# A streaming encoder layer: the depthwise convolution taken at two steps instead of one per attention batch

## The diff under test

Each piece of 512 frames does two steps in each batch instead of one, so that a chunk lies in four batches instead of eight, and the pieces start at batches 6, 26, 46, 66 and 87 instead of 6, 38, 70, 102 and 139. The numbers of the layer norms, and of the loads of x and of the output weights, follow from these. What the convolution computes, its matmuls, its copies and the other work's batch numbers are as they were.

```diff
-    RATE = [1, 1, 1, 1, 4]
-    C0 = [6, 38, 70, 102, 139]
+    RATE = [2, 2, 2, 2, 4]
+    C0 = [6, 26, 46, 66, 87]

     def conv_end(j, c):
         return C0[j] + (8 * (c + 1) - 1) // RATE[j]
```

## The program it belongs to

```python
u = u_a * sigmoid(u_g);  q, k = rmsnorm per head;  logf = log_sigmoid(f + b_f)
# group A, 512 channels
y = depthwise_causal_conv(u_hist, conv_w, width=31) + conv_b
y = layernorm over channels(y) * ln_g + ln_b;  conv_out = silu(y)
# group B, 8 heads of 64
s = q @ k.T / 8 + cum_q - cum_k;  attn = softmax(causal(s)) @ v
x = x + g1 * (concat(conv_out, attn) @ w_out)
h = rmsnorm(x, norm2_g) * (1 + sc2) + sh2
x = x + g2 * ((silu(h @ w_gate) * (h @ w_up)) @ w_down)
```

## Baseline

| part of the span | PE busy | ACT busy | granted PE clock |
|---|---|---|---|
| 100 to 300 us, projections | 168.2 of 200 | 121.5 | 0.93, then 0.90 |
| 300 to 600 us, attention and convolution | 225.6 of 300 | 187.9 | 0.74 to 0.94 |
| 800 to 1187 us, feed-forward | 380.8 of 387 | 41.2 | 1.00 |

### One profiled run, no edit

The page is one execution under the profiler, slowest core; times in us unless marked ns, Lnnn a source line. Parts: engine busy times, 40 slices in busy tenths (PEclk is TensorE's granted clock), DMA queues, the critical chain, the costliest instruction groups (busy, mean ns, idle before and its releaser), DMA issues.

```text
span 1186.2 us, 20728 instructions; the slowest of 8 cores (1181.2 to 1186.2 us)
## 1 busy us (share of the span) xinstructions
PE 983.8 (83%) x7279; PEld 499.5 (42%) x7400; DVE 429.5 (36%) x786; ACT 442.0 (37%) x779; POOL 191.3 (16%) x278
## 2 busy tenths in 40 slices
PE   0137879798588687877689888999999999999998
PEld 0113434345344343433345564444444444444453
DVE  2685565654232424344425653112112212111111
ACT  2106666665345667575824553111111111100000
POOL 2304445424422222221100000000000000000000
PEclk9988989898699797988779999999999999999999
DMA  9951221101947574651297120196222110333311
GB/s 285 246 100 54 90 72 72 63 37 74 82 111 137 112 150 100 127 82 28 51 225 303 72 81 1 36 161 115 49 43 42 37 36 1 104 120 124 124 55 62
DMA packets 55253, 114.51 MB, mean 97 GB/s; under 512 B 20976, under 2 KB 29680, under 8 KB 51568
## 3 DMA queue, kind: packets, MB, share of 16 engines
q0 software_dynamic: 8208, 41.55, 20.3%
q1 hardware_dynamic: 46368, 67.43, 18.5%
q10 hardware_dynamic: 576, 4.19, 1.1%
HBM read 118.78 MB, written 26.33 MB: 122 GB/s over the span
## 4 chain that ended last, share of the span: by engine, by line
PE 59%; ACT 15%; DVE 11%; issue 9%; DMA 2%; POOL 1%; SPq 1%; ACTq 1%; DVEq 0%; POOLq 0%
PE ps L1128 58%; DVE arena L793 2%; DVE arena L829 2%; ACT arena L609 2%; DVE arena L917 2%; ACT arena L705 2%; ACT arena L645 1%; ACT arena L591 1%; ACT arena L738 1%; DMA arena<-xt 1%; ACT arena L741 1%; ACT arena L654 1%; SPq L360 1%; ACT arena L629 1%; DMA arena<-arena 1%
## 5 line engine op out<-in xcount | busy, mean ns | idle before, releaser
L1128 PE MATMUL ps<-arena 128*128 128x512 bf16 (+9 forms) x6943 | 963.3, 308 | 181.9 <-ACT arena L705 39.7
L1128 PEld LDWEIGHTS ps<-arena 128*128 128x128 bf16 (+3 forms) x7064 | 479.7, 105 | 658.6 <-issue 309.1
L705 ACT ACTIVATE arena<-ps 128x1024 bf16<-128x1024 f32 (+1 forms) x160 | 140.2, 893 | 95.5 <-PE ps L1128 94.5
L1101 DVE TENSOR_TENSOR arena<-ps,arena 128x512 bf16<-128x512 f32 (+1 forms) x110 | 63.6, 596 | 242.0 <-PE ps L1128 241.8
L766 ACT ACTIVATE arena<-ps 128x512 f32<-128x512 f32 (+1 forms) x110 | 57.4, 522 | 249.0 <-PE ps L1128 248.2
L1120 DVE SCALAR_TENSOR_TENSOR arena<-ps,arena 128x512 f32<-128x512 f32 x32 | 23.9, 750 | 127.7 <-PE ps L1128 117.4
L560 POOL DMA_DIRECT2D arena<-w_gu x11 | 5.8, 531 | 378.5 <-PE ps L1128 378.5
L609 ACT ACTIVATE arena<-arena 128x128 bf16<-128x128 f32 x112 | 46.1, 482 | 51.6 <-DVE arena L793 51.6
L793 DVE TENSOR_TENSOR arena<-arena 128x1024 f32<-128x1024 f32 (+1 forms) x34 | 44.3, 1304 | 46.9 <-ACT arena L602 46.9
L451 POOL TENSOR_TENSOR arena<-arena 128x512 f32<-128x512 f32 (+1 forms) x34 | 35.5, 1043 | 80.7 <-ACT arena L657 80.7
L418 POOL TENSOR_TENSOR arena<-arena 128x512 f32<-128x512 f32 (+1 forms) x17 | 24.2, 1422 | 92.8 <-ACT arena L591 92.8
(11 more groups left out here) (112 smaller groups left out, 498.6 us busy)
## 6 DMA issues: line engine op xcount, KB each, us to landing
arena<-xt SPq DMA_DIRECT2D x32, 512.0 KB, 17.7
arena<-w_gu POOLq DMA_DIRECT2D x11, 1024.0 KB, 8.3
arena<-arena SPq DMA_DIRECT2D x256, 33.8 KB, 3.5
arena<-w_ada POOLq DMA_DIRECT2D x16, 512.0 KB, 7.0
x_scratch<-arena SPq DMA_DIRECT2D x16, 512.0 KB, 4.6
arena<-x_scratch SPq DMA_DIRECT2D x16, 512.0 KB, 7.2
yp<-arena SPq DMA_DIRECT2D x32, 256.0 KB, 2.1
arena<-w_ada ACTq DMA_DIRECT2D x4, 1024.0 KB, 15.7
```

The costliest lines, as they stand in the source:

```text
L705: e.activation(out=PT[n % 3][:, 0:w], in_=bank(pair(n), 1024)[:, 0:w], func=AF.Exp).then_inc(*sig("pt", n))
L1101: e.tensor_tensor(out=hid[:, f, t0:t0 + n], in0=bank(bank_of("up", f, ci))[:, 0:n], in1=sil[k % 2][:, 0:n], op=ALU.mult).then_inc(*sig("hi ...
L1128: return e.matmul(out=out, lhsT=lhsT, rhs=rhs, start=start, stop=stop, skip_group_check=True)
```

## Timing with the edit

The edit cost 3.2% of the run time.

The kernel became slower: 1226.0 us median (1223.5 to 1227.3) against 1188.3 us for the kernel before, a ratio of 1.0315 with a 95% interval of 1.0300 to 1.0329. The profiled execution took 1226.34 us; its slowest core spans 1224.8 us. In what follows 1% is 11.9 us. Executions disturbed by a lower granted clock and over 1.5% above the fastest of their kernel are not used: two of four with a quarter of the bytes in each copy, two of ten of the control, and one of four with the loads held back (with it the median is 1215.5 us, without it 1214.6).

The account below looks back on a forecast made before the run. The prediction took SyncE's issue of copies to bound attention up to batch 95, about 530 us; 64 batches in 77 us then end at 607, against about 600. With 1 us saved on x: 6 us more, 1195 us, range 1181 to 1206.

Parts of the forecast that it names:

- the chain that bounds the early batches: From 307 us, SyncE's issue of copies, 227 us in all, lets batch 95 come no sooner than about 530 us.
- the tail: After batch 95: up to 64 batches with little beside them, 1.2 us each, 77 us, ending at 607 us.
- the earlier loads: At the end of attention: x, loaded from 595.6 us before, comes earlier and saves about 1 us.
- The other side: In attention, fewer loads beside copies: 0.63 us a copy, batch 95 at 512, about 1177 us total; faster 0.23.
- the sum: Attention ends at 607 us instead of about 600, 7 more, less 1 for x: 6 us more, 1195 us.

Follow-up runs that it names:

- the control: The kernel before the change, with four copies of 128 partitions for each chunk in place of sixteen, shifted views not made: 1179.2 us, ratio 0.9909.

## Review

### Why the prediction had the direction and not the size

The forecast was 1195 us, 1181 to 1206; the kernel took 1226.0. Slower was right, by 3.2% instead of 0.5%.

**The main cause, as measured.** The convolution reads shifted copies that SyncE issues one after the other, 16 for a chunk (a quarter of the channels of one of its five pieces). At 0.71 us a copy a chunk takes 11.4 us, and two steps a batch ask for one every four batches. TensorE works through its program in order, so its waits for copies grew from 9.4 to 42.9 us and the attention waited with it. With four copies of 128 partitions in place of sixteen of 32, same bytes but without the shifts of the views, the changed kernel took 1194.4 us, 32 us less, and no wait for a copy was left; with sixteen copies of a quarter of the bytes it stayed at 1224.5 to 1225.9. So the number of copies that one queue issues is the limit. The Trainium skill's page "DMA: Bandwidth & Descriptors" says under "Rules for kernel authors" that many small transfers are better made one large one, and that below 64 KB mostly overhead is paid. The trace agrees with the advice: the sixteen copies, 33.8 KB each but for the running streams, took a median of 0.592 us each to issue, and those of four times the bytes 0.594.

**Right, and not by luck: the chain that bounds the early batches.** The prediction named this queue as the bound and took the issue time from the queue's own row, less the waits for buffers: 227 us for all copies. Measured: 227.56 us. It then counted 220 of them without giving a reason, and put the end of the convolution at batch 95 at about 530 us. Batch 96 in fact began its exponential at 539.2 us: 9 of the 31 us that were missed.

**Wrong: the tail.** The step was "up to 64 batches are then left, with little beside them; at 1.2 us a batch this is 77 us". From the first of their exponentials to the last they took from 539.2 to 637.5 us, 98 us: 21 of the 31 us. Part of this is the rate itself. The stretches that the prediction read it from, at the end of the kernel before, hold 8 and 7 batches in 10 us each, 1.33 us a batch and not 1.2; with that, 64 batches would have been 85 us. The larger part is that the tail was taken to be bare. It was not: up to batch 129 it still held modulation weights, each load of which starts when the one before has been used, and the loads that the change moved fell on these (next step). The first 33 of the 64 batches took 60 us, to 599.5 us; the other 31, from the batch on that uses the last of the modulation weights, began within 38 us, about 1.27 us each. With the moved loads held back the 64 batches took 88.3 us. So 10 us of the 21 are the moved loads, 8 the rate that was misread, and some 3 are left without a measured cause.

**Wrong in sign: the earlier loads.** The prediction gave about 1 us of gain to loading x sooner. The loads of x and of the output weights follow the end of the convolution, and so came into the middle of the loads of modulation weights; one of these took 19.65 us where 7.0 was usual, and TensorE waited 10.0 us. With x and the output weights held back to about where they were, and nothing else changed, no load of modulation weights took over 8.2 us, and the kernel took 1214.6 us, 11 us less (ratio 1.0221 in place of 1.0315).

**The other side** that the prediction named, a copy of 0.63 us and a time of 1177 us, did not come: the mean stayed 0.71 us, and was 0.70 with a quarter of the bytes.

**What is left of the sum.** With both causes removed the changed kernel took 1177.9 us, and the kernel before with the same cheap copies 1179.2. The new order of the convolution has no effect of its own that these runs can tell: what it cost was the pace of the copies and the loads that moved with it. Open is a smaller thing: with two steps a batch but the old starting batches the kernel took 1203.6 us, 15 us more than before, and TensorE waited 54.0 us for exponentials where it had waited 39.7; why that way of alternating is dear was not settled.

### What to carry to other kernels

Before work is packed more densely, look at the queue that feeds it: if its row of issues is nearly as long as the stage, and its own waits are short, it is a second bound just under the first, and a denser schedule runs into it. Ask also which transfers are started by the end of the work that is moved, and what they will meet at their new place. Here fewer and larger copies took the bound away; issuing part of the copies from a second engine was not tried. A rate for "bare" batches may only be taken from a stretch in which the same other work is present.

### What the hardware showed that was not expected

The time to issue a copy from SyncE hardly depends on its size: 0.70 us for 136 columns of 32 partitions (224.82 us for 320) and 0.71 for 540 columns, the median of both being 0.592; with 128 partitions a copy of 540 columns had a median of 0.594 us, and the loads of x, 512 KB each, took 4.52 us for eight. The Trainium skill's page "DMA: Bandwidth & Descriptors" says under "Issuing engines are not separate DMA queues" that the sequencer's time to initiate a DMA is usually small relative to the DMA itself. For a single copy the trace agrees: it landed a median of 2.8 us after its issue and took 0.59 us (median) of the queue. But the copies overlapped on their way and the issues did not, so 320 issues, 227.56 us of a stage of 333, bounded it.

A load of 512 KB of modulation weights, issued by GpSimd, took 19.65 us with the loads of the output weights, on the same queue, and of x, on SyncE's, around it; in the kernel before such loads took a median of 7.0 us, and with those other loads held back 8.2 at the most.
